# High weight tiles of the output and down products against both activation parts in one matmul

**Trace summary.** One profiled execution on the slowest core, in us unless ns is written; L12 is line 12 of the kernel. 1 busy time (PEld: TensorE's weight loads), 2 busy tenths in 40 slices (PEclk: granted clock), 3 DMA queues, 4 the chain that ended last, 5 costly groups with the idle time before them and its releaser, 6 DMA issues.

```text
span 1941.0 us, 29827 instructions
## 1 busy us (share of the span) xinstructions
PE 1832.4 (94%) x12118; PEld 1257.7 (65%) x12118; DVE 746.2 (38%) x1575; ACT 615.3 (32%) x1093; POOL 85.7 (4%) x104
## 2 busy tenths in 40 slices
PE   5999999999999999998999999999999999999997
PEld 3855899999899999967444445444444444444446
DVE  2575677556677645275122121121121121221216
ACT  3466555444455445375111111111111111110115
POOL 0010111000111001001000000000000000000001
PEclk8999999999999999989899999999999999999998
DMA  9638555554555545105999999999999999999991
GB/s 395 245 159 342 219 185 183 185 228 174 191 207 189 177 177 184 68 1 197 372 424 426 423 428 424 425 427 426 425 428 425 426 427 426 426 427 425 428 423 47
DMA packets 64941, 592.80 MB, mean 305 GB/s; under 512 B 6000, under 2 KB 9328, under 8 KB 10448
## 3 DMA queue, kind: packets, MB, share of 16 engines
q1 hardware_dynamic: 64416, 589.75, 74.6%
q10 hardware_dynamic: 432, 1.71, 0.2%
HBM read 590.39 MB, written 1.05 MB: 305 GB/s over the span
## 4 chain that ended last, share of the span: by engine, by line
PE 52%; DMA 28%; DVE 11%; ACT 6%; issue 3%; SPq 1%; ACTq 0%; POOL 0%; DVEq 0%
DMA ring<-in_experts 27%; PE ps L2364 15%; DVE wd_lo L1175 6%; ACT wd_hi L717 4%; PE ps L2374 3%; PE ps L1857 3%; PE ps L1853 3%; PE ps L1854 3%; PE ps L2351 2%; PE ps L2133 2%; PE ps L2128 2%; PE ps L2129 2%; PE ps L1907 2%; PE ps L1871 1%; PE ps L1872 1%
## 5 line engine op out<-in xcount | busy, mean ns | idle before, releaser
L2364 PE MATMUL ps<-ring,A 128*64 128x512 f32 x2112 | 468.5, 597 | 38.8 <-ACT A L1057 22.8
L2364 PEld LDWEIGHTS ps<-ring,A 128*64 128x64 f32 x2112 | 168.8, 137 | 333.7 <-issue 333.0
L1716 DVE TENSOR_TENSOR A<-ps,W 128x512 f32<-128x512 f32 x66 | 45.4, 688 | 788.8 <-PE ps L2401 788.8
L1175 DVE TENSOR_TENSOR wd_lo<-ring,wd_hi 128x2048 fp32r<-128x2048 f32 x107 | 245.3, 2296 | 185.2 <-ACT wd_hi L717 185.2
L1853 PE MATMUL ps<-aL_hi,wd_hi 128*128 128x256 f32 x1040 | 256.8, 285 | 3.7 <-ACT wd_hi L717 2.0
L1854 PE MATMUL ps<-aL_lo,wd_hi 128*128 128x256 f32 x1040 | 254.9, 283 | 0.0
L717 ACT ACTIVATE wd_hi<-ring 128x2048 fp32r<-128x2048 f32 x107 | 203.8, 1906 | 118.1 <-PE ps L2133 69.8
L2374 PE MATMUL ps<-ring,A 128*64 128x512 f32 x1056 | 233.9, 595 | 0.0
L1853 PEld LDWEIGHTS ps<-aL_hi,wd_hi 128*128 128x128 f32 x1040 | 199.4, 192 | 6.4 <-issue 5.2
L1854 PEld LDWEIGHTS ps<-aL_lo,wd_hi 128*128 128x128 f32 x1040 | 199.5, 192 | 0.1
L1046 ACT ACTIVATE A<-ps 128x512 f32<-128x512 f32 x66 | 39.4, 597 | 472.6 <-PE ps L2364 472.6
(11 more groups left out here) (364 smaller groups left out, 2197.9 us busy)
## 6 DMA issues: line engine op xcount, KB each, us to landing
ring<-in_experts SPq DMA_DIRECT2D x198, 2048.0 KB, 17.2
ring<-in_weights SPq DMA_DIRECT2D x161, 1024.0 KB, 5.0
hT<-in_x SPq DMA_DIRECT2D x1, 1024.0 KB, 7.6
hT<-in_ctx SPq DMA_DIRECT2D x1, 1024.0 KB, 15.0
hT<-in_weights SPq DMA_DIRECT2D x1, 1024.0 KB, 5.7
tab<-in_tables ACTq DMA_DIRECT2D x1, 768.0 KB, 10.4
out<-aT SPq DMA_DIRECT2D x2, 384.0 KB, 2.5
A<-in_tables SPq DMA_DIRECT2D x1, 548.0 KB, 6.0
```

What stands on the lines that cost most here:

```text
L1175: dve.tensor_tensor(wd_lo[:, b], cell(PLAN[name]["first"][k]["cell"]), wd_hi[:, b].bitcast(F32), ALU.subtract).then_inc(split_lo, 1)
L1716: dve.tensor_tensor(m_gl[:, j].rearrange("p c h n -> p (c h) n"), ps[:, 6 + j, :].rearrange("p (c n) -> p c n", c=8), b_up[:, bass.ds(e * ...
L2364: mm = pe.matmul(ps[h * CAP:(h + 1) * CAP, 4 + j, :], xg[:, c, :], w[:, c, h], start=(c == 0), stop=(c == KC - 1))
```

**Timings so far.**

| | before |
|---|---|
| time, median of 3 runs | 1940.83 us (1940.30 to 1942.86) |
| span of the profiled execution | 1941.0 us |
| TensorE matmul busy | 1832.4 us (94%), 12118 matmuls |
| weight load busy | 1257.7 us (65%) |
| VectorE busy | 746.2 us (38%) |
| ScalarE busy | 615.3 us (32%) |
| chain that ended last | TensorE 52%, DMA 28%, VectorE 11%, ScalarE 6% |
| of it, DMA of the experts' weights | 27% of the span |

**Reference program.**

```python
h = h + g1 * y_lat                       # y_lat = attention @ win_w_o, or mixed @ sc_w_out
h = h + g2 * conv_ffn(modulate(rms_norm(h, norm_ffn[i]), sh2, sc2), ffn_w_up[i], ffn_conv[i], ffn_w_down[i])
...
mix = jnp.concatenate([rmsnorm(o_nsa, gn_nsa[i]), rmsnorm(o_fox, gn_fox[i])], axis=-1)
h = h + mix @ w_out[i]
h = h + moe(rmsnorm(h, ln2[i]), w_router[i], b_router[i], w_up[i], b_up[i], w_down[i], b_down[i])
```

**Change tried.** Each high weight tile of the products named above meets `hi` and `lo` activations in one matmul of 512 columns: hi·hi lands in the left half of a bank and hi·lo in the right. The lo·hi matmuls, still of 256 columns, now land in the right half. The residual adds the right half and then the left one; a semaphore `h_half` orders the two. In the down products the last item still uses three matmuls of 256 columns into the left half, each bank after VectorE has added its right half, which the ninth-indexed item finished. `sc_hi` and `sc_lo`, and the other two pairs of parts, are viewed as one tensor.

```diff
+H_HALVES = dict(win_out=0, down0=8, sc_out=16, down1=24, w_out=32)
...
-        aL_hi = placed("aL_hi", ring_at + 4 * (CELLS + 4) * CELL, KC * T)[:].rearrange("p (c t) -> p c t", c=KC)
-        aL_lo = placed("aL_lo", ring_at + 4 * (CELLS + 5) * CELL, KC * T)[:].rearrange("p (c t) -> p c t", c=KC)
...
+        aL_both = placed("aL_both", ring_at + 4 * (CELLS + 4) * CELL, 2 * KC * T)[:].rearrange("p (i c t) -> p i c t", i=2, c=KC)
+        aL_hi, aL_lo = aL_both[:, 0], aL_both[:, 1]
+        ff_both = placed("ff_both", A_at, FC * TT)[:].rearrange("p (c i t) -> p i c t", c=FC, i=2)
+        ff_hi, ff_lo = ff_both[:, 0], ff_both[:, 1]
...
+            def residual_half(n, half, gate, signal):
+
+                h = hT[:, n, 0:T]
+                dve.scalar_tensor_tensor(out=h, in0=ps[:, n, half * T:(half + 1) * T], scalar=mod[:, gate + n, 0:1], in1=h,
+                                         op0=ALU.mult, op1=ALU.add).then_inc(signal, 1)
...
+            def residual(signal, gate, splits, halves):
 
                 for n in range(KC):
                     if n in splits:
                         split_item(*splits[n])
...
+                    dve.wait_ge(signal, n + 1)
+                    residual_half(n, 1, gate, h_half)
+                    dve.wait_ge(h_half, halves + n + 1)
+                    residual_half(n, 0, gate, h_updated)
+
+            def down_residual(L, gate):
+
+                for n in range(KC):
+                    dve.wait_ge(*ffn_at(L, "right", n + 1))
+                    residual_half(n, 1, gate, h_half)
+                for n in range(KC):
+                    dve.wait_ge(*ffn_at(L, "down", n + 1))
+                    dve.wait_ge(h_half, H_HALVES["down0" if L == 0 else "down1"] + n + 1)
+                    residual_half(n, 0, gate, h_updated)
...
+            def plain_residual(signal, halves):
                 for n in range(KC):
...
+                    h = hT[:, n, 0:T]
+                    dve.wait_ge(signal, n + 1)
+                    dve.tensor_tensor(h, ps[:, n, T:TT], h, ALU.add).then_inc(h_half, 1)
+                    dve.wait_ge(h_half, halves + n + 1)
+                    dve.tensor_tensor(h, ps[:, n, 0:T], h, ALU.add).then_inc(h_updated, 1)
...
+            def halves(n):
+
+                return ps[:, n, :].rearrange("p (i t) -> p i t", i=2)
+
+            def wide_tile(bank, name, k, half, parts, signal):
+
+                n, b, cols = split_count(name, k), split_buf(name, k), slice(half * P, half * P + P)
+                pe.wait_ge(split_hi, n)
+                for c in range(KC):
+                    pe.matmul(halves(bank), wd_hi[:, b, c, cols], parts[:, :, c, :], start=(c == 0), stop=False)
+                pe.wait_ge(split_lo, n)
+                for c in range(KC):
+                    mm = pe.matmul(ps[:, bank, T:TT], wd_lo[:, b, c, cols], parts[:, 0, c, :], start=False, stop=(c == KC - 1))
+                mm.then_inc(signal, 1)
...
                 for n in range(KC):
-                    split_tile(ps[:, n, 0:T], name, n // 2, n % 2, hi, lo, signal)
+                    wide_tile(n, name, n // 2, n % 2, parts, signal)
                 norm(after)
...
-                                    pe.matmul(ps[:, n, 0:T], hi[:, k, n * P:(n + 1) * P], ff_hi[:, kk], start=(kk == 0), stop=False)
-                                    pe.matmul(ps[:, n, 0:T], hi[:, k, n * P:(n + 1) * P], ff_lo[:, kk], start=False, stop=False)
+                                    pe.matmul(halves(n), hi[:, k, n * P:(n + 1) * P], ff_both[:, :, kk], start=(kk == 0), stop=False)
                         pe.wait_ge(split_lo, split_count(down, j))
                         for n in range(KC):
                             for k in range(2):
-                                mm = pe.matmul(ps[:, n, 0:T], lo[:, k, n * P:(n + 1) * P], ff_hi[:, 2 * j + k], start=False, stop=False)
-                        mm.then_inc(ffn_sem["fed"], 1)
+                                mm = pe.matmul(ps[:, n, T:TT], lo[:, k, n * P:(n + 1) * P], ff_hi[:, 2 * j + k], start=False,
+                                               stop=(j == 9 and k == 1))
+                            if j == 9:
+                                mm.then_inc(ffn_sem["right"], 1)
+                        if j < 9:
+                            mm.then_inc(ffn_sem["fed"], 1)
                     else:
...
                         for n in range(KC):
+                            pe.wait_ge(h_half, H_HALVES[down] + n + 1)
                             for k in range(2):
...
-            first_tiles([ps[:, t, 0:T] for t in range(4)], "w_out", (0, 1), w_out_done)
+            first_tiles(range(4), "w_out", (0, 1), w_out_done, wide=True)
...
-                split_tile(ps[:, n, 0:T], "w_out", n // 2, n % 2, aL_hi, aL_lo, w_out_done)
+                wide_tile(n, "w_out", n // 2, n % 2, aL_both, w_out_done)
```

More of the change, by code:

```diff
@@ L210, in build @@
         norm_inv, norm_scaled, norm_hi, norm_lo = sem("norm_inv"), sem("norm_scaled"), sem("norm_hi"), sem("norm_lo")
-        h_updated = sem("h_updated")
+        h_updated, h_half = sem("h_updated"), sem("h_half")
         def placed(name, at, size, parts=P):
@@ L223, in build @@
         ctx_f = A[:, 2048:2048 + KC * T].rearrange("p (c t) -> p c t", c=KC)
-        aL_hi = placed("aL_hi", ring_at + 4 * (CELLS + 4) * CELL, KC * T)[:].rearrange("p (c t) -> p c t", c=KC)
-        aL_lo = placed("aL_lo", ring_at + 4 * (CELLS + 5) * CELL, KC * T)[:].rearrange("p (c t) -> p c t", c=KC)
-        ff_hi = placed("ff_hi", A_at, FC * TT)[:].rearrange("p (c t) -> p c t", c=FC)[:, :, 0:T]
-        ff_lo = placed("ff_lo", A_at, FC * TT)[:].rearrange("p (c t) -> p c t", c=FC)[:, :, T:TT]
+        aL_both = placed("aL_both", ring_at + 4 * (CELLS + 4) * CELL, 2 * KC * T)[:].rearrange("p (i c t) -> p i c t", i=2, c=KC)
+        aL_hi, aL_lo = aL_both[:, 0], aL_both[:, 1]
+        ff_both = placed("ff_both", A_at, FC * TT)[:].rearrange("p (c i t) -> p i c t", c=FC, i=2)
+        ff_hi, ff_lo = ff_both[:, 0], ff_both[:, 1]
         g_lo = placed("g_lo", ring_at, 4 * CELL)[:].rearrange("p (b k n) -> p b k n", b=4, k=KC)
         g_hi = placed("g_hi", ring_at + 4 * 4 * CELL, 4 * CELL)[:].rearrange("p (b k n) -> p b k n", b=4, k=KC)
-        sc_hi = ctx_lo
-        sc_lo = placed("sc_lo", A_at + 4 * 4096, KC * T)[:].rearrange("p (c t) -> p c t", c=KC)
+        sc_both = placed("sc_both", A_at + 4 * 2048, 2 * KC * T)[:].rearrange("p (i c t) -> p i c t", i=2, c=KC)
+        sc_hi, sc_lo = sc_both[:, 0], sc_both[:, 1]
         split_hi, split_lo = sem("split_hi"), sem("split_lo")
@@ L303, in build @@
         wo_out = sem("wo_out")
-        FFN_COUNTS = dict(up=2 * FC, center=2 * FC, shift=4 * FC, silu=FC, act=FC, act_hi=FC, act_lo=FC, fed=10, down=KC)
+        FFN_COUNTS = dict(up=2 * FC, center=2 * FC, shift=4 * FC, silu=FC, act=FC, act_hi=FC, act_lo=FC, fed=9, right=KC, down=KC)
         ffn_sem = {k: sem("ffn_" + k) for k in FFN_COUNTS}
@@ L339, in used @@
             if name in ("down0", "down1"):
-                return ffn_at(int(name[-1]), *(("fed", k + 1) if k < 10 else ("down", KC)))
+                return ffn_at(int(name[-1]), *(("fed", k + 1) if k < 9 else ("right" if k == 9 else "down", KC)))
             if name == "w_in":
@@ L1338, in win_attention @@
                 split_item("win_out", 1)
-            def residual(signal, Tn, gate, splits, first=0):
+            def residual_half(n, half, gate, signal):
[3 more added lines that the diff above has]
+            def residual(signal, gate, splits, halves):
                 for n in range(KC):
@@ L1387, in ffn @@
                 dve.wait_ge(mod_ready, modulated(NORM_GROUPS[2 * L + 1]))
-                residual(ffn_sem["down"], T, 48 * L + 40, {}, KC * L)
+                down_residual(L, 48 * L + 40)
                 split_item(after, 0)
@@ L1422, in short_conv @@
                 dve.wait_ge(mod_ready, modulated(NORM_GROUPS[2]))
-                residual(sc_out, T, 48 + 16, {2: ("sc_out", 2), 4: ("sc_out", 3), 7: ("up1", 0)})
+                residual(sc_out, 48 + 16, {2: ("sc_out", 2), 4: ("sc_out", 3), 7: ("up1", 0)}, H_HALVES["sc_out"])
             def block2_in():
@@ L1572, in attention2 @@
                 split_item("w_out", 1)
-            def plain_residual(signal, src, value=lambda n: n + 1):
+            def plain_residual(signal, halves):
                 for n in range(KC):
-                    dve.wait_ge(signal, value(n))
-                    dve.tensor_tensor(hT[:, n, 0:T], src(n), hT[:, n, 0:T], ALU.add).then_inc(h_updated, 1)
+                    h = hT[:, n, 0:T]
[3 more added lines that the diff above has]
+                    dve.tensor_tensor(h, ps[:, n, 0:T], h, ALU.add).then_inc(h_updated, 1)
             def route():
@@ L1810, in _ @@
             dve.wait_ge(mod_ready, modulated(max(ATT_GROUPS.values())))
-            residual(wo_out, T, 16, {2: ("win_out", 2), 4: ("win_out", 3), 7: ("up0", 0)})
```

(31 more changed lines are left out.)

**After the run.** Run time stayed within half a per cent, down by 0.13%.

| | before | after |
|---|---|---|
| time, median of 20 runs each | 1942.08 us | 1939.11 us |
| ratio of after to before, 95% interval | | 0.9987 (0.9981 to 0.9993) |
| span of the profiled execution | 1941.0 us | 1936.4 us |
| matmuls | 12118 | 11606 |
| TensorE, weight load, VectorE, ScalarE busy | 1832.4, 1257.7, 746.2, 615.3 us | 1827.9, 1229.7, 763.0, 615.8 us |

What follows compares the result with a forecast made beforehand. The prediction took TensorE to bound the changed stages. From 1940.8 us it took off 12.3 for merged matmuls and added 4.4 for additions, giving 1932.9, taken as 1933.5 us, between 1929.5 and 1938.5.

Steps and rivals of the forecast that it cites:

- The sign: Whole kernel: it gets faster, with a chance of 0.80 for faster by over 0.2%.
- The price of the merged matmul: Five products: one 512-column matmul replaces two of 256, 0.024 us less for each of 512 pairs, 12.3 us in all.
- by them I estimate 0.216 us for one here, its load hidden behind the one before: High-weight matmuls: the experts' loads, two every 0.43 us, price one 512-column matmul at 0.216 us against 0.24 a pair.
- The additions, put at 4.4 us: Ends of the five products: VectorE now adds two halves, which gives back 4.4 us together.
- Window output, put at 1 us: End of window output: one more addition ahead of the weight split and one behind delay the norm about 1 us.
- Convolution's output, put at 1 us: End of short convolution's output: additions ahead of and behind a split ending just before the last chunk's addition, about 1 us.
- Down products, put at 0.7 us each: Both down products: right halves added under the last item's matmuls, left ones start about 1 us late, catch up; 0.7 each.
- Last output product, put at 1 us "for the same reason": Second block's output product: charged 1 us, as where the last chunk waits for a weight split.
- Time saved in them should reach the end: Changed stages: TensorE hardly idles and the expert stream starts when they are done, so their 12.3 us saving carries through.
- The rival named in the prediction: High-weight matmuls: 512 columns cost 0.24 us like two of 256, only 4.4 us of additions stay, 1945; slower: chance 0.06.

**Why the prediction was wrong.**

The forecast was 1933.5 us, 7.3 us below the 1940.83 us that the kernel before had then; the measured ratio is 0.9987, 3 us less. The sign was right. The price of the merged matmul, the main term, was not, and the other sizes were off as well.

The main cause of the measured outcome is the price of one 512-column matmul. It takes 0.229 to 0.230 us from start to start where two of 256 columns take 0.240, so the change saves 0.010 to 0.011 us on each of 512 pairs, 5.5 us in all, and nearly half of that is given back behind the products. With each wide matmul issued as two again and both additions kept, the gain was gone (ratio 1.0003, 0.9994 to 1.0012).

**The step that failed: "by them I estimate 0.216 us for one here, its load hidden behind the one before".** It put the saving at 0.024 us a pair, 12.3 us in all, more than twice what it is. The estimate came from the experts' weight loads, which come in twos every 0.43 us, and it took each load for one matmul and the matmuls to run one after the other. Neither holds. The experts' matmuls have 64 weight columns each and write the two halves of the output partitions in turn; with both written to the same half there was one record every 0.43 us, and the up product of a pass took 27.6 us instead of 13.9. And each of these float32 matmuls leaves two records: 32 of them stand in the up product of a pass, with 64 records. So one matmul over 512 columns takes 0.86 us there and two run side by side; 0.216 us is half the time of a record and the time of no matmul. What does price the dense matmuls is their own line: 0.120 us at 256 columns, 0.174 at 384 and 0.229 at 512 in three kernels, which is 0.054 us for 128 columns and about 0.011 us for the matmul itself. One matmul instead of two saves that 0.011 us, once. It is not the loading of 128 weight columns alone: with only 64 of them loaded, 512 columns still took 0.230 us.

**The additions, put at 4.4 us, cost 1.7 to 2.1 us.** With the right halves' additions left out the five ends came 2.1 us sooner in all than in the changed kernel, and with only the additions introduced they came 1.7 us later than before. The parts below are differences between the changed kernel and the one without these additions.
- Window output, put at 1 us: 0.50. The split ahead of the last chunk now ends after the last tile is done, as was said, but by only about 0.3 us, and one more addition follows it.
- Convolution's output, put at 1 us: 0.16. The prediction took the split to end just before the last chunk is due. Already before the change it held that chunk's addition until 1.9 us after TensorE's last tile, because its weight item lands late; in the changed kernel the ring cell is free at 510 us and the transfer takes 4.72 us. So the additions ahead of it fall into idle time.
- Down products, put at 0.7 us each: 0.30 and 0.26. The left additions catch up as was said; what stays is a weight split of 2.54 and 2.56 us instead of 2.28, which starts while the Pool engine adds the last squares. In ten such splits of five kernels the split is the longer the longer they overlap, 2.36 us at 0.22 us of overlap and 2.63 us at 0.48.
- Last output product, put at 1 us "for the same reason", a weight split ahead of the last chunk: 0.91. The size came out by luck. No split stands between these additions; TensorE's router matmuls, which use the added chunks, wait 0.44 us behind the sixth tile and 0.46 us behind the last.

**"Time saved in them should reach the end"** holds for the down products, where 1.5 of 1.8 us arrive, and behind the experts' first matmul nothing is lost (1020.8 us to the end in both). It does not hold for the convolution's output: TensorE finishes 0.61 us sooner and the next stage starts 0.04 us sooner, and even without the additions 0.20. There the norm waits for the late weight item, its split and the sum of squares that takes 2.54 us under that split. The output products together give nothing: with only the down products wide the kernel took 1939.60 us (0.9989, 0.9980 to 0.9999), as much as with all five, and in one profile of each kernel the stages agree, 3.0 us from the down products alone and 2.9 us from all five.

The rival named in the prediction, a wide matmul at the price of two, missed by about as much on the other side: the wide one saves 0.011 us, between its nothing and the 0.024 that was claimed, and 1945 us was not reached.

By stages the account closes. TensorE finishes four of the products 4.8 us sooner with 448 of the pairs, which makes 5.5 us for 512; less 2.1 us of additions and 0.4 us at the convolution's output even without them, 3.0 us are left, against 2.9 read. What stays open is why a dense matmul has 0.011 us of its own beside its columns.

**What to carry to other kernels.**

Price a new matmul shape from matmuls of the same type, and from starts at two column counts: the saving of a merge is only the part that does not grow with columns. Count the records of a line against the matmuls in the program, as one matmul may leave two. Before taking a distance between two matmuls of another kind as the time of each, look at whether they write different output partitions, as such a pair may run side by side. Where a merge on TensorE needs a second addition behind it, it pays in long accumulations (160 pairs and 8 additions at an end here) and not in short ones (64 pairs and the same 8 additions).

**What the runs showed of the hardware.**

- A matmul of the rounded type at full clock takes about 0.011 us and 0.054 us for each 128 moving columns. The Trainium skill, page "TensorE: Matmul & The Clock Gate", section "Back-to-back issue gap", gives N/2.4 + 2.5 ns for an isolated gap at the full clock. By it an estimate is 0.109 us at 256 columns and 0.216 us at 512. Here it is 0.120 and 0.229 us, with another weight load ahead of each; the measurement decides.
- A float32 matmul of 512 columns with 64 weight columns leaves two records. Two records take 0.43 us together when they write different halves of the output partitions, and 0.43 us each when they write the same half. The Trainium skill, the same page, section "Part 3: Packing small matmuls — row/col tiling", has tiles at different positions of the array run concurrently; these runs agree, 13.9 against 27.6 us for a pass's up product.
- Half the weight columns shorten a 256-column matmul from 0.120 to 0.113 us, and a 512-column one not at all (0.229 and 0.230 us).
- VectorE's split of a weight item (128x2048) and the Pool engine's addition (128x256) hold each other up. A split that starts under a running addition takes 2.36 to 2.63 us instead of 2.28, each by the overlap less about 0.13 us; an addition that starts under a running split takes up to 2.74 us instead of 0.73.
- The granted clock fell for a moment at the start of the last output product, behind a stretch in which TensorE worked only in part, in some executions and not in others, whatever the kernel. The window view of the kernel before, two stretches (us, busy us and count of each engine, granted clock, DMA share, GB/s):

```profile
880.00:885.00 5.00, 2.72 (x20) 1.84 (x20) 4.24 (x7) 2.84 (x7) 0.00 (x0) 1.00 0.36 100
885.00:890.00 5.00, 4.62 (x28) 4.32 (x27) 4.85 (x12) 2.09 (x5) 0.00 (x0) 0.66 0.72 244
```

  A mean of 0.66 is part 1.2 and part 2.4 GHz. The high matmuls of the first four tiles took 9.67 us here, and 8.89 us with the same matmuls in two executions in which the clock stayed at 1.00: 0.78 us of a profile's span that no change of the kernel explains, as much as one output product was to gain.
